# Low parts written over the raw weight units, memory sums from a row copy, and stages placed anew, in a streamed eight-core layer

**Trace summary.** The page is one execution under the profiler, slowest core; times in us unless marked ns, Lnnn a source line. Parts: engine busy times, 40 slices in busy tenths (PEclk is TensorE's granted clock), DMA queues, the critical chain, the costliest instruction groups (busy, mean ns, idle before and its releaser), DMA issues.

```text
span 920.7 us, 8893 instructions; the slowest of 8 cores (911.8 to 920.7 us)
## 1 busy us (share of the span) xinstructions
PE 776.5 (84%) x3422; PEld 611.5 (66%) x3422; DVE 699.3 (76%) x511; ACT 589.8 (64%) x503; POOL 100.4 (11%) x87
## 2 busy tenths in 40 slices
PE   5999998999999985699988797877878776777776
PEld 4887877878888864487776676655656555555554
DVE  3787668676776778988873789977787777787776
ACT  4756565556556677667673688776667666766664
POOL 3530002000000008101220600000000000000000
PEclk9999999999999998799996899999999999899998
DMA  8978886867777797799999989999999999999993
GB/s 229 323 214 259 277 270 215 265 228 250 246 240 252 239 290 260 214 334 336 341 330 322 273 279 338 340 333 340 342 331 342 340 345 333 342 345 340 332 314 116
DMA packets 41514, 268.43 MB, mean 292 GB/s; under 512 B 4864, under 2 KB 5632, under 8 KB 9984
## 3 DMA queue, kind: packets, MB, share of 16 engines
q1 hardware_dynamic: 41184, 267.80, 89.1%
q10 hardware_dynamic: 288, 0.06, 0.0%
HBM read 267.32 MB, written 0.52 MB: 291 GB/s over the span
## 4 chain that ended last, share of the span: by engine, by line
PE 40%; DMA 28%; DVE 17%; ACT 9%; issue 4%; SPq 2%; POOL 0%; ACTq 0%; DVEq 0%; POOLq 0%
DMA raw<-w_stream 19%; DVE w_lo L827 10%; DMA late_raw<-w_stream 9%; PE light_ps L1207 7%; PE light_ps L1208 6%; ACT w_hi L576 5%; PE heavy_ps L1136 3%; DVE late_lo L827 3%; PE heavy_ps L1119 3%; PE heavy_ps L1138 3%; PE heavy_ps L1137 3%; PE heavy_ps L1121 3%; PE heavy_ps L1120 3%; PE heavy_ps L1152 2%; PE heavy_ps L1154 2%
## 5 line engine op out<-in xcount | busy, mean ns | idle before, releaser
L827 DVE TENSOR_TENSOR w_lo<-raw,w_hi 128x2048 fp32r<-128x2048 f32 (+1 forms) x162 | 348.7, 2164 | 124.8 <-ACT w_hi L576 124.5
L576 ACT ACTIVATE w_hi<-raw 128x2048 fp32r<-128x2048 f32 (+1 forms) x162 | 286.2, 1783 | 129.4 <-PE light_ps L1208 84.2
L1207 PE MATMUL light_ps<-w_hi,act 128*128 128x512 f32 x312 | 132.7, 425 | 46.9 <-DVE w_lo L827 44.8
L827 DVE TENSOR_TENSOR w_lo<-late_raw,w_hi 128x2048 fp32r<-128x2048 f32 (+1 forms) x59 | 122.8, 2094 | 34.4 <-ACT w_hi L576 34.2
L1208 PE MATMUL light_ps<-w_lo,act 128*128 128x512 f32 x312 | 126.4, 405 | 0.0
L576 ACT ACTIVATE w_hi<-late_raw 128x2048 fp32r<-128x2048 f32 (+1 forms) x59 | 101.9, 1736 | 33.4 <-DMA late_raw<-w_stream 28.3
L1207 PEld LDWEIGHTS light_ps<-w_hi,act 128*128 128x128 f32 x312 | 60.8, 195 | 73.4 <-DVE w_lo L827 59.6
L1207 PE MATMUL light_ps<-w_hi,hidden 128*128 128x512 f32 x132 | 58.8, 445 | 25.0 <-DVE w_lo L827 24.9
L1207 PE MATMUL light_ps<-w_hi,h 128*128 128x512 f32 x192 | 76.2, 397 | 3.3 <-DVE w_lo L827 3.3
L1208 PE MATMUL light_ps<-w_lo,h 128*128 128x512 f32 x192 | 74.9, 390 | 0.0
L561 POOL TENSOR_TENSOR t<-x,par 128x256 f32<-128x256 f32 x12 | 13.9, 1158 | 505.6 <-DVE x L827 476.6
(11 more groups left out here) (232 smaller groups left out, 1299.2 us busy)
## 6 DMA issues: line engine op xcount, KB each, us to landing
raw<-w_stream SPq DMA_DIRECT2D x172, 1024.0 KB, 11.6
late_raw<-w_stream SPq DMA_DIRECT2D x69, 1024.0 KB, 22.4
raw<-w_stream SPq DMA_DIRECT2D x20, 256.0 KB, 13.0
raw<-x_t SPq DMA_DIRECT2D x3, 1024.0 KB, 14.8
late_raw<-w_stream SPq DMA_DIRECT2D x8, 256.0 KB, 15.7
raw<-x_t SPq DMA_DIRECT2D x4, 256.0 KB, 8.4
raw<-mem_t SPq DMA_DIRECT2D x1, 1024.0 KB, 12.6
late_raw<-mem_t SPq DMA_DIRECT2D x1, 1024.0 KB, 4.8
```

The costliest lines, as they stand in the source:

```text
L576: return nc.scalar.activation(dst, src, ACT.Copy, **kw)
L827: return nc.vector.tensor_tensor(dst, a, b, op)
L1207: mm(dst, tokens, hi, start=k == 0, stop=False)
```

**Starting point.**

| | before |
|---|---|
| time, median of 3 runs (range) | 923.3 us (921.92 to 923.32) |
| profiled execution, its time | 922.53 us |
| its span, slowest core (all cores) | 920.7 us (911.8 to 920.7) |
| busy: TensorE, VectorE, ScalarE, GpSimd | 776.5, 699.3, 589.8, 100.4 us |
| moved by DMA, mean rate | 268.43 MB, 292 GB/s |
| one high part on ScalarE, mean | 1,783 ns |
| one low part on VectorE, mean | 2,164 ns |

**Reference program.**

```python
h = rmsnorm(x, norm_mix_g)
q_a, k_a, v_a, q_b, k_b, v_b = split(h @ w_in)
o_a = swa_sink_attention(rope(q_a), rope(k_a), v_a, sinks)
o_b = stick_breaking_attention(q_b, k_b, v_b)
gates = sigmoid(h @ w_gate + b_gate)
x = x + (gates[0] * (o_a @ w_branch_a) + gates[1] * (o_b @ w_branch_b)) @ w_out
k, v = rmsnorm(mem, norm_mem_g) @ w_xkv
x = x + cross_attention(rmsnorm(x, norm_cross_g) @ w_xq, k, v) @ w_xo
g, u = split(rmsnorm(x, norm_ffn_g) @ w_gu)
x = x + (silu(g) * u) @ w_down
return rmsnorm(x, final_norm_g)
```

**Patch.**

- A unit's low part is written over its raw buffer, so a raw buffer is taken until TensorE is through with its unit. There are seven such buffers in the first part and six more in the second, and four slots for high parts, later five; the slots of the low parts are gone.
- A raw buffer is chosen by the turn at which it comes free.
- Squares of the memory: summed by ScalarE from a second copy of the memory in rows (2 MB more to load, ahead of the second and third key pair), where GpSimd had squared and added the transposed copy and TensorE summed it.
- The turns of 12 blocks (four of queries, eight of gates) are plain transposes, and VectorE adds the two halves; the token's norm factor goes into ScalarE's copy.
- The gate's bias and the weights of the second and third norm are applied by VectorE in place of GpSimd.
- Some stages hang at other turns, on ScalarE, VectorE or on all engines.

The diff, cut to its core:

```diff
-SLOTS, LATE_SLOTS = 3, 1
+SLOTS, LATE_SLOTS = 4, 1
...
-MEM_AFTER = TURN["k", PAIRS - 1] + 7
+MEM_LATER = 7
+MEM_AFTER = TURN["k", PAIRS - 1] + MEM_LATER
 MEM_BEFORE = [RUN_BEFORE[MEM_AFTER] + 1 + 3 * m for m in range(MEM_PARTS)]
+MEM_ROWS_BEFORE = (STREAM.index(("k", 1)), STREAM.index(("k", 2)))
...
+    if i in MEM_ROWS_BEFORE:
+        ARRIVALS.append(("mem_rows_in", MEM_ROWS_BEFORE.index(i)))
...
-RAW_SLOTS = 5
-RAW_LATE = [(FIRST_LATE + 6, H_FREE), (FIRST_LATE + 6, H_FREE)]
+RAW_SLOTS = 7
+LATE_AT = [6, 6, 7, 6]
+RAW_LATE = [(FIRST_LATE + LATE_AT[0], "keys"), *((FIRST_LATE + at, H_FREE) for at in LATE_AT[1:])]
 RAW_LATE += [(TURN["mem", 7] + 8, end_of("x_q", 0)), (TURN["mem", 7] + 9, TURN["mem", 7])]
+
+
+def free_at(arrival):
+
+    kind, i = arrival
+    if kind == "unit":
+        return TURN[STREAM[i]]
+    if kind == "x_in":
+        return TURN["v", i - 1] + 0.5 if i else -0.5
+    before = (MEM_BEFORE if kind == "mem_in" else MEM_ROWS_BEFORE)[i]
+    return TURN[STREAM[before - 3]] + 0.5
+
+
 RAW_SLOT, RAW_BEFORE, RAW_USE = [], [], []
 last_in = [-1] * RAW_SLOTS
 used, in_parts = ([0] * (RAW_SLOTS + len(RAW_LATE)) for _ in range(2))
 for n, arrival in enumerate(ARRIVALS):
     last_in += [-1] * sum(arrival == ("unit", first) for first, _ in RAW_LATE)
-    s = last_in.index(min(last_in))
+    free = [free_at(ARRIVALS[at]) if at >= 0 else -1 for at in last_in]
+    s = free.index(min(free))
...
+MOVED = {("copy", 20): (1, 0, 0), ("gate_sigmoid", 0): (0, 1, 0), ("k_out", 4): (-2, 0, 0),
+         ("k_out", 7): (0, 0, -1), ("norm", 0): (-2, 0, 0), ("sb_scores", 5): (0, 0, -2),
+         ("sb_sum", 7): (0, 0, -1), ("split", 20): (1, 0, 0), ("swa_values", 0): (1, 0, 0),
+         ("turn", 23): (0, 0, 1), ("x_values", 0): (0, 1, 0)}
+
+
+last_turn = {}
+
+
 def stage(turn, name, n=0):
-    STAGES[turn].append((name, n))
+    turn = min(turn + MOVED.get((name, n), (0, 0, 0))[0], UNITS - 1)
+    last_turn[name] = max(turn, last_turn.get(name, 0))
+    STAGES[last_turn[name]].append((name, n))
...
-stage(TURN["k", PAIRS - 1] + 4, "gate_sigmoid")
+stage(end_of("gate", 7) + 3, "gate_sigmoid")
...
+def in_order(engine):
+    placed, last = [], {}
+    for turn in range(UNITS):
+        for name, n in STAGES[turn]:
+            at = RUN_BEFORE[turn] + MOVED.get((name, n), (0, 0, 0))[engine]
+            last[name] = max(at, last.get(name, 0))
+            placed.append((last[name], (name, n)))
+    return sorted(placed, key=lambda place: place[0])
+
+
+ON_ACT, ON_DVE = in_order(1), in_order(2)
...
+        def unit_buffer(n, stack=ctx):
+
+            with ExitStack() as lo:
+                w_lo[n] = sb(f"w_lo{n}", [P, UK * BW], F32R, lo)
+            raw[n] = sb(f"raw{n}", [P, UK * BW], F32, stack)
...
-                        sp_.wait_ge(lo_done, at_ + 1)
+                        sp_.wait_ge(unit_done, TURN[STREAM[at_]] + 1)
                 elif RAW_SLOT[n] >= RAW_SLOTS:
 
-                    sp_.wait_ge(unit_done, RAW_LATE[RAW_SLOT[n] - RAW_SLOTS][1] + 1)
+                    after = RAW_LATE[RAW_SLOT[n] - RAW_SLOTS][1]
+                    if after == "keys":
+                        sp_.wait_ge(k_ready, PAIRS)
+                    else:
+                        sp_.wait_ge(unit_done, after + 1)
...
-            def mem_part(m):
-
-                n = ARRIVAL_OF["mem_in", m]
-                part = raw[RAW_SLOT[n]][:].rearrange("p (k s) -> p k s", k=KT // 2)
-                squares = kv_x[:].rearrange("p a b -> p (a b)").rearrange("p (k s) -> p k s", k=KT // 2)
-                pool.wait_ge(raw_in[RAW_SLOT[n]], 16 * RAW_USE[n])
-                nc.gpsimd.tensor_tensor(squares, part, part, ALU.mult).then_inc(mem_squared, 1)
-                pool.wait_ge(mem_squared, m + 1)
-                for width in (4, 2, 1):
-                    link(nc.gpsimd.tensor_tensor(squares[:, 0:width, :], squares[:, 0:width, :],
-                                                 squares[:, width:2 * width, :], ALU.add))
-                if m == 0:
-                    link(nc.gpsimd.tensor_copy(mem_sum[:], squares[:, 0, :]))
-                else:
-                    nc.gpsimd.tensor_tensor(mem_sum[:], mem_sum[:], squares[:, 0, :], ALU.add).then_inc(mem_summed, 1)
+            nc.gpsimd.tensor_copy(own_sum.rearrange("p (a t) -> p a t", a=2), over_tiles(sq_sum[:, 0:T], 2))\
+                .then_inc(sum_twice, 1)
...
-                    if kind == "gate":
+                    if kind in ("out", "x_out"):
+
                         drained_by(pool, "turn", i)
-                        nc.gpsimd.tensor_tensor(gates[:, tiles_, :], gates[:, tiles_, :],
-                                                over_tokens(B_GATE + NB * n, NB), ALU.add).then_inc(biased, 1)
-                    elif kind in ("out", "x_out", "down"):
+                        add_squares(kind, n)
+                    elif kind == "down":
 
                         drained_by(pool, "turn", i)
-
-                        pool.wait_ge(act_lo, {"out": TO_X_Q, "x_out": TO_FFN, "down": TO_END}[kind])
-                        gain = {"out": G_CROSS, "x_out": G_FFN, "down": G_FINAL}[kind]
-                        nc.gpsimd.tensor_tensor(t[:, tiles_, :], x[:, tiles_, :], over_tokens(gain + NB * n, NB),
+                        pool.wait_ge(act_lo, TO_END)
+                        nc.gpsimd.tensor_tensor(t[:, tiles_, :], x[:, tiles_, :], over_tokens(G_FINAL + NB * n, NB),
                                                 ALU.mult).then_inc(gained, 1)
-                        if kind != "down":
-                            add_squares(kind, n)
...
+                    sqrt(rstd_twice[:], after_ps[:, 1, 2 * TT:2 * TT + 2])
...
-                    ac.wait_ge(biased, 8)
+                    drained_by(ac, "turn", NUMBER["gate", 6])
+                    drained_by(ac, "turn", NUMBER["gate", 7])
...
+                    ac.wait_ge(mem_squared, MEM_PARTS)
+                    sqrt(mem_rstd[:], mem_sum[:]).then_inc(mem_rooted, 1)
...
+                elif kind in ("q_a", "q_b", "gate"):
+                    ac.wait_ge(rstd_ready, 1)
+                    copy(y[i % 2][:], light_ps[:, i % 2, :], scale=rstd_twice[:, 0:1]).then_inc(copied, 1)
...
+                if kind == "mem_rows_in":
+
+                    ac.wait_ge(raw_in[s], 16 * RAW_USE[n])
+                    nc.scalar.activation(src[:], src[:], ACT.Square, accum_out=mem_sum[:, i:i + 1]).then_inc(mem_squared, 1)
                     continue
...
-                    tt(qa[:, tiles_, :], ps, own, ALU.mult).then_inc(empty, 1)
+                    link(nc.vector.tensor_copy(qa[:, tiles_, :], halves[:, :, 0, :]))
+                    tt(qa[:, tiles_, :], halves[:, :, 1, :], qa[:, tiles_, :], ALU.add).then_inc(empty, 1)
                 elif kind == "q_b":
                     for g in range(2):
                         rows, cols = diagonal(g)
-                        last = tt(qb_diag[rows, tiles_, cols], ps[rows, :, :], over_tiles(rstd[rows, 0:T], NB), ALU.mult)
+                        last = nc.vector.tensor_copy(qb_diag[rows, tiles_, cols], halves[rows, :, 0, :])
+                    link(last)
+                    for g in range(2):
+                        rows, cols = diagonal(g)
+                        last = tt(qb_diag[rows, tiles_, cols], halves[rows, :, 1, :], qb_diag[rows, tiles_, cols], ALU.add)
                     last.then_inc(empty, 1)
                 elif kind == "gate":
 
                     if n == 0:
                         drained_by(dve, "swa_values")
-                    tt(gates[:, tiles_, :], ps, own, ALU.mult).then_inc(empty, 1)
+                    link(tt(gates[:, tiles_, :], halves[:, :, 0, :], over_tokens(B_GATE + NB * n, NB), ALU.add))
+                    tt(gates[:, tiles_, :], halves[:, :, 1, :], gates[:, tiles_, :], ALU.add).then_inc(empty, 1)
...
+                        drained_by(dve, "turn", i)
+                        gain = {"out": G_CROSS, "x_out": G_FFN}[kind]
+                        tt(t[:, tiles_, :], x[:, tiles_, :], over_tokens(gain + NB * n, NB), ALU.mult)\
+                            .then_inc(gained, 1)
                         return
...
-                    tt(w_lo[SLOT[i]][:], src[:], f(w_hi[SLOT[i]][:]), ALU.subtract).then_inc(lo_done, 1)
+                    tt(w_lo[RAW_SLOT[n]][:], src[:], f(w_hi[SLOT[i]][:]), ALU.subtract).then_inc(lo_done, 1)
...
-                s = SLOT[STREAM.index(unit)]
-                return (part[s][:, width * n:width * (n + 1)] for part in (w_hi, w_lo))
+                i = STREAM.index(unit)
+                cols = slice(width * n, width * (n + 1))
+                return w_hi[SLOT[i]][:, cols], w_lo[RAW_SLOT[ARRIVAL_OF["unit", i]]][:, cols]
...
+                elif kind in ("q_a", "q_b", "gate"):
+                    for b in range(NB):
+                        last = nc.tensor.transpose(dst[:, P * b:P * (b + 1)], y[i % 2][:, P * b:P * (b + 1)], ident[:])
...
-                elif name == "mem_stats":
-                    pe.wait_ge(mem_summed, 1)
```

(69 more changed lines are left out.)

48 lines of the change are left out of this document (24 added, 24 removed).

**After the run.** Run time went down by 3.2%.

The changed kernel takes 892.8 us (median of 4; the longest is 908.6), against 922.6 us before: a ratio of 0.9684, 95% interval 0.9663 to 0.9705. That is 29 us faster, more than twice the 14 us that I forecast, and outside my range of 898 to 919 us. Some executions of all these kernels show cores at a lower clock and a longer time, which the ratios leave out where the time is over 1.5% longer, and of such a profile a core at the usual clock is read.

What follows compares the result with a forecast made beforehand. The prediction took TensorE to bound the kernel to about 300 us and the weight stream the last 520 us, with neither full between. Its sum was 923 - 11 - 3 + 1 = 910 us, shaded to 909, 8 in 10 between 898 and 919.

Steps and rivals of the forecast that it cites:

- Where the kernel is bound: Whole kernel: TensorE bounds it up to about 300 us, the weight stream in the last 520 us at 338 GB/s.
- the stream's pause between 300 and 400 us: Stream at 260 and 254 GB/s there, losing 24 us, some 6 us of it in TensorE's own stage.
- 11 us from this stretch: From 300 to 400 us: 11 us of the 18 us lost by the stream were expected back.
- GpSimd's squares slowed VectorE: From 300 to 400 us: GpSimd's memory squares lengthen VectorE's low parts; without them VectorE gets some 11.5 us back.
- the 11.5 us of VectorE's time: VectorE time regained where it is full, from low parts of the memory (7.4 us) and of the units (4.2 us).
- 7.4 us (the memory's low parts): While GpSimd runs, a memory low part takes 1,396 ns on VectorE, otherwise 472 ns: 8 x 0.92 = 7.4 us.
- The other 4.2 us: Units' low parts take 2,399 ns in that stretch, 2,164 ns over the whole run: 18 x 0.235 = 4.2 us.
- my term for the buffers: Fourth high slot helps a little; raw buffers stay taken until TensorE is through, with 1 us allowed as lost.
- From 460 to 580 us: Around 520 to 580 us the stream loses 6 us; norm weights on VectorE and an earlier first norm regain 3 us.
- The places: Moved stages: no gain of their own, only the first norm coming earlier, within the 3 us around 520 to 580 us.
- 12 blocks of plain transposes: Transposes on TensorE, listed among the costs, taken as about even for TensorE.
- My way to a slower kernel: Raw buffers come free too late, TensorE waits for weights before 300 us, kernel ends at 930 us; slower: 0.08.

**Why the prediction was right in direction and too small.**

**The main cause.** The change gives 29 us (ratio 0.9684, 0.9663 to 0.9705), and two parts of it together give 20.7 us, most of it: weight buffers that hold raw and low part in one place, with a fourth slot for high parts, and memory sums taken off GpSimd. Added to the kernel before, the buffers alone made it 0.9884 of its time (11 us), and the buffers and the sums 0.9777 (20.7 us). The last 8 us or so come with the places, the norm weights, the gate's bias and the turns. Taken out of the changed kernel, the buffers cost most by far: 20 us (0.9902 in place of 0.9684).

**Where the kernel is bound: right, but not where it could be won.** I said that TensorE bounds the kernel to about 300 us, the weight stream the last 520 us, and that the stream's pause between 300 and 400 us is what can be won. From 300 to 400 us the stream moved 6.2 MB more than before, which at 339 GB/s is 18 us of the 29; its rate from 360 to 400 us went from 254 to 341 GB/s. I had forecast 11 us from this stretch. But the last key block, at the end of TensorE's stage, came 13 us earlier, and I had counted that stage as closed, but for a little from the fourth slot.

**GpSimd's squares slowed VectorE: right, and the size is near.** While GpSimd squared and added the memory, the eight low parts of its first half took 10.6 us on VectorE, one of them 3.8 us; without it eight take 3.2 us. With only the sums put back on GpSimd, one low part takes 3.8 us again and the kernel loses 7 us; added to the buffers, the sums give 10 us. I had said 11 us for this stretch, the fourth slot's little included. Of the 11.5 us of VectorE's time behind it, 7.4 us (the memory's low parts) were measured rightly. The other 4.2 us (the units' low parts, 2,399 against 2,164 ns) had a wrong base: the 2,164 ns are a mean in which quarter units are mixed with whole ones. In the kernel after, with GpSimd idle to 400 us, whole units take 2,307 ns from 300 to 410 us, which makes it 18 x 0.092 = 1.7 us. Five more low parts, of units in the late buffers, lost some 2.3 us (three with a mean of 2,728 ns, two of 2,822 ns); I had left them out, so the 4.2 us came out near the truth by luck.

```profile
L876 DVE TENSOR_TENSOR w_lo<-raw,w_hi 128x2048 fp32r<-128x2048 f32 x27 | 62.0, 2307 | 6.4 <-ACT w_hi L618 6.4
```

The Trainium skill, "SBUF — State Buffer", section "SBUF: two separate sides", says that VectorE and GpSimd share one pair of ports as an exclusive lock, held for a whole instruction, where a VectorE instruction has two SBUF inputs and the GpSimd instruction reads SBUF. By that rule one short instruction can take as long as a long one of GpSimd; the trace agrees, with 3,825 ns for one of eight low parts and 472 ns for the quickest. The long one starts inside GpSimd's square, which is over at 361.71 + 5.58 = 367.29 us, and ends 0.3 us behind it:

```profile
361.71 5.58 POOL L507 TENSOR_TENSOR kv_x<-late_raw 128x2048 f32<-128x2048 f32 x1 [0.57 <-DMA late_raw<-mem_t]
363.75 3.83 DVE L1063 SCALAR_TENSOR_TENSOR mem_both<-raw,par,mem_both 128x256 fp32r<-128x256 f32 x1
```

The square itself, which started 0.2 us behind a low part of 2.29 us on VectorE, took 5.58 us, and the other square of the same size 3.60 us.

**The buffers: the step that failed.** The step was my term for the buffers: I gave the fourth high slot "a little", and for the raw buffers that stay taken longer I allowed 1 us of loss. I had counted buffers, and found nearly the same number. The runs show 11 us gained with the buffers alone and 20 us lost without them, and some 12 us for the fourth high slot by itself (903.0 us, the shortest with three slots, against 0.968 of that chip's 919.9, 891 us; the other two times were 10 us longer). The slot acts where I had seen nothing to win, since TensorE looked full before 300 us. With three slots in the changed kernel TensorE waits 15 times for a low part, 10.6 us in all, has done 5.7 us less work by 300 us, and the last key block comes at 328.1 us; with four it waits 3 times, 4.7 us, and the block comes at 318.0. ScalarE can write a high part only once TensorE is through with that slot's last unit, and the low part comes after it; so the fourth slot lets both get one unit further ahead. The joint buffers by themselves were not tried; 20 less 12 leaves some 8 us for them.

**The parts gain by each other: not foreseen.** My sum added separate gains. Here the buffers alone give 11 us and the rest without them 9 us, but both together 29 us. The rest moves work onto VectorE and ScalarE ahead of 300 us (VectorE busy for 182 us of 60 to 300 us after, 172 before), which with three slots TensorE feels as waits: 15 short ones for a low part, 10.6 us, where the kernel before had 7, 3.9 us, besides the one of 10.6. The buffers, for their part, can't keep the stream at full rate while VectorE is held up at 360 to 380 us: with the buffers alone it ran at 307 GB/s from 360 to 400 us, with the memory sums moved as well at 340. This reading of the pairing is argued from the waits; what the runs show is the times of the combinations.

**From 460 to 580 us: the mechanism right, the size off.** I expected 3 us from norm weights on VectorE and an earlier norm, and looked from 520 us on only; from 460 to 520 us the stream ran at 315 GB/s, a loss of 4 us that I had put at nothing. The weights and the bias alone are worth 4 us. The stream gained (342 - 310) x 60 + (340 - 310) x 60 = 3.7 MB there, 11 us, of which the rest came with the other parts: with the buffers and the sums, but the weights on GpSimd, it ran at 328 and 340 GB/s.

**The places: missed.** I gave them nothing but the earlier norm. With the table of moved stages empty the kernel takes 903.2 and 905.5 us, 8 us more, and the last key block comes 8.5 us later. But on top of the buffers alone the places give only 2 us by the ratios, 6 us either way, though they bring the last key block forward by 5 us there too. While the memory sums stay on GpSimd, the memory's low parts come only 2 us earlier. That the places pay more once the sums are out of the way fits this, but no pair of runs shows it with certainty.

**The turns: right for the time, not for TensorE.** I had put 12 blocks of plain transposes at "about even for TensorE". A turn takes 0.44 us of TensorE's chain in place of 0.84 us, but with the old turns in the changed kernel the last key block comes at the same 318.0 us, and the kernel took 894.1 us in the one time that there is, some 3 us more. So the work was not even, and that it hardly counts is luck.

**My way to a slower kernel** was raw buffers that come free too late while keys and values are computed. It didn't happen: with the buffers alone the stream moved at 253 GB/s from 60 to 300 us, against 248 in the kernel before, and the last key block came at 324.8 us, against 331.1.

What stays open: which stage of the table of moved ones counts, what the joint buffers are worth without the fourth slot, and how the 8 us beyond buffers and sums divide; no run took these apart.

**What to carry to other kernels.**

Where weights pass through a chain of engines (load, high part, low part, matmul), count the slots at each step of the chain, not only the buffers in all: one more slot between ScalarE and TensorE was worth some 12 us here, with TensorE 98% busy from 60 to 300 us by the profile. Before a gain is summed from several parts, ask whether each can be had while the others' waits still stand, and where it matters run the pairs: here 11 and 9 us made 29. A milestone that moves forward, as the last key block did by 5 us with the moved stages on top of the buffers, can be worth much less at the end (2 us here, within the noise) if the next stage still waits for something else. And look at the forms behind a mean: 2,164 ns per low part was a mix of whole and quarter units.

**What the hardware showed that I had not expected.**

- A VectorE instruction that takes 472 ns took 3,825 ns once while GpSimd worked on SBUF. A mean (1,396 ns over eight) hides that; the smallest, median and largest (472/940/3825) show it.
- Four transposes of 128 x 128 f32 take 0.44 us of TensorE's chain and four f32 matmuls of 64 columns 0.84 us, although the median of one row is 272 and 275 ns: the matmuls have two rows each, and rows overlap. The chain's pieces, not the length of one row, give the cost.
